# mLSTM steps on quarter tiles, eight projection tiles moved into Strassen pairs

**Trace summary.** One profiled execution on the slowest core, in us unless ns is written; L12 is line 12 of the kernel. 1 busy time (PEld: TensorE's weight loads), 2 busy tenths in 40 slices (PEclk: granted clock), 3 DMA queues, 4 the chain that ended last, 5 costly groups with the idle time before them and its releaser, 6 DMA issues.

```text
span 2074.9 us, 33269 instructions
## 1 busy us (share of the span) xinstructions
PE 2033.7 (98%) x12946; PEld 1883.0 (91%) x12946; DVE 1139.6 (55%) x1991; ACT 691.4 (33%) x1046; POOL 106.4 (5%) x193
## 2 busy tenths in 40 slices
PE   6899999999999999999999999999999999999998
PEld 3479999999999999999999999998999999987886
DVE  5877866666666644444444244343434777782224
ACT  5864333333333334343434312222222422232221
POOL 1001000000000000000000000000000100000000
PEclk9999999999999999999999999999999999999999
DMA  8982333433333361324231426262634566643223
GB/s 299 320 257 85 100 113 111 121 107 112 106 106 108 97 188 38 117 55 118 55 109 53 142 82 160 88 158 63 160 95 105 189 205 186 193 155 124 79 80 154
DMA packets 295005, 269.48 MB, mean 130 GB/s; under 512 B 17904, under 2 KB 243944, under 8 KB 292880
## 3 DMA queue, kind: packets, MB, share of 16 engines
q1 hardware_dynamic: 282272, 214.74, 35.6%
q0 software_dynamic: 12656, 53.68, 7.1%
HBM read 230.55 MB, written 37.82 MB: 129 GB/s over the span
## 4 chain that ended last, share of the span: by engine, by line
PE 91%; DVE 4%; ACT 1%; DMA 1%; issue 1%; SPq 0%; POOL 0%; DVEq 0%; POOLq 0%; ACTq 0%
PE bank L1844 27%; PE bank L1853 14%; PE bank L2127 10%; PE bank L1924 8%; PE bank L1917 8%; PE bank L1918 8%; PE bank L1755 3%; PE bank L1991 2%; PE bank L1818 2%; PE bank L2052 2%; PE bank L1799 2%; PE bank L2043 1%; PE bank L2054 1%; PE bank L1963 1%; DMA Y<-in_x_sample_dram 1%
## 5 line engine op out<-in xcount | busy, mean ns | idle before, releaser
L1844 PE MATMUL bank<-XH,WH 128*128 128x320 f32 x2048 | 478.3, 315 | 0.7 <-issue 0.7
L1844 PE MATMUL bank<-XL,WH 128*128 128x320 f32 x2048 | 466.4, 309 | 0.0
L785 ACT ACTIVATE WH<-RAW 128x1024 fp32r<-128x1024 f32 x158 | 167.3, 1059 | 786.0 <-PE bank L1853 654.8
L1100 DVE TENSOR_TENSOR WL<-RAW,WH 128x1024 fp32r<-128x1024 f32 x156 | 190.7, 1223 | 372.1 <-ACT WH L785 371.9
L1844 PEld LDWEIGHTS bank<-XH,WH 128*128 128x128 f32 x2048 | 340.4, 188 | 4.3 <-issue 2.9
L1844 PEld LDWEIGHTS bank<-XL,WH 128*128 128x128 f32 x2048 | 342.4, 188 | 0.0
L1853 PE MATMUL bank<-XH,WL 128*128 128x320 f32 x2048 | 326.1, 310 | 0.0
L1853 PEld LDWEIGHTS bank<-XH,WL 128*128 128x128 f32 x2048 | 305.7, 188 | 0.0
L901 ACT ACTIVATE WH<-RAW 128x1024 fp32r<-128x1024 f32 x137 | 145.2, 1060 | 269.5 <-PE bank L1924 213.2
L1301 DVE TENSOR_TENSOR WL<-RAW,WH 128x1024 fp32r<-128x1024 f32 x137 | 167.5, 1222 | 98.0 <-ACT WH L901 98.0
L1918 PE MATMUL bank<-XL,WH 128*128 128x320 f32 x504 | 148.7, 309 | 0.0
(11 more groups left out here) (256 smaller groups left out, 2898.6 us busy)
## 6 DMA issues: line engine op xcount, KB each, us to landing
RAW<-in_w_in_dram SPq DMA_DIRECT2D x170, 512.0 KB, 3.8
proj_dram<-OUTS POOLq DMA_DIRECT2D x92, 320.0 KB, 2.7
WORK<-in_w_ada_dram SPq DMA_DIRECT2D x54, 512.0 KB, 4.5
RAW<-in_w_ada_dram SPq DMA_DIRECT2D x42, 512.0 KB, 5.2
RAW<-in_w_out_dram SPq DMA_DIRECT2D x32, 512.0 KB, 3.8
WORK<-proj_dram SPq DMA_DIRECT2D x20, 640.0 KB, 4.6
WORK<-proj_dram POOLq DMA_DIRECT2D x32, 320.0 KB, 3.3
RAW<-in_w_proj_a_dram SPq DMA_DIRECT2D x16, 512.0 KB, 4.9
```

Source lines behind the costliest of these rows:

```text
L785: nc.scalar.activation(WH[:, w_slot(gs), :], RAW[:, slot, :], ACT.Copy).then_inc(hi_done, 1)
L1100: V.tensor_tensor(WL[:, w_slot(gs), :], RAW[:, gs % 4, :], WH[:, w_slot(gs), :].bitcast(F32), ALU.subtract).then_inc(lo_done, 1)
L1844: pe.matmul(banks[n][:, 0:HALF_TOK], wh[:, k, :], x[:, k0 + k, n * HALF_TOK:(n + 1) * HALF_TOK], start=(first and k == 0 and wi == 0), sto ...
```

**Starting point.**

| | us |
|---|---|
| median of 3 runs (2077.3 to 2078.32) | 2077.71 |
| profiled execution | 2076.5 |
| its span, first to last instruction | 2074.9 |
| PE busy | 2033.7 (98%) |
| DVE busy | 1139.6 (55%) |
| ACT busy | 691.4 (33%) |
| POOL busy | 106.4 (5%) |

**Reference program.**

```
u = rmsnorm(x, norm_pre_w) * (1 + scale) + shift
aq, ak, av, az, mq, mk, mv, mo, mz, mg, ga, gb = split(u @ w_in)
y_b = attention(aq, ak, av) * silu(az)          # 16 heads, 4 key heads
y_a, C, n, m = mlstm(mq, mk, mv, mo, mz, mg)    # 4 heads x 256, two directions
merged = sigmoid(ga) * (y_a @ w_proj_a) + sigmoid(gb) * (y_b @ w_proj_b)
y = x + gate * rmsnorm(merged @ w_out, norm_post_w)
```

**Change tried.** T_L1 moves from 46 to 54 and T_L2 from 66 to 74, so there are 25 pairs, still 20 tiles in L1, and 16 in L2: L2_TILES is 4. The pairs take over the columns of mq to mz that L1 had before, but four; L1 takes 16 of the merge gates' columns and those four; L2 takes the other 16.

In L2 every engine now counts quarters r = 0 to 15 in place of halves. On PE a half has 24 of its high matmuls in the first quarter, and the other 8 and the low ones in the second, and a step may stand ahead of either; the context's scores stand between the high and the low products of the half at r = 5. DVE makes the low split at the end of each second quarter, behind its step, where before it stood ahead of the step. The head's y comes at r = 14, in the last half of a head; before it came in the last but one. SP's loop over the heads is written out, and the state stores of a head come behind the weights of the next head's first tile. POOL waits for the variance ahead of the third tile's spill.

```diff
-T_PAIR, T_L1, T_L2, T_MERGE, T_OUT, T_END = 4, 46, 66, 90, 106, 122
+T_PAIR, T_L1, T_L2, T_MERGE, T_OUT, T_END = 4, 54, 74, 90, 106, 122
-L1_TILES, L2_TILES = 5, 6
+L1_TILES, L2_TILES = 5, 4
```

On SP:

```diff
-            with sp.Fori(0, 4) as h:
-                def states_out(r):
+            def states_out(h):
+                for r, there in enumerate((ml_upd, ml_cbd)):
+                    sp.wait_ge(there, h + 1)
...
+            for h in range(M_HEADS):
                 for k in range(L2_TILES):
-                    in_tile(T_L2 + k, L2_TILES * h, COL_MERGE + P * (8 + k) + L2_TILES * P * h)
+                    in_tile(T_L2 + L2_TILES * h + k, 0, COL_MERGE + P * (16 + L2_TILES * h + k))
+                    if k == 0 and h:
+                        states_out(h - 1)
                     if k == 1:
-                        head_loads()
-                sp.wait_ge(ml_upd, h + 1)
-                states_out(0)
-                sp.wait_ge(ml_cbd, h + 1)
-                states_out(1)
+                        head_loads(h)
+            states_out(M_HEADS - 1)
```

On POOL:

```diff
-                    spill(T_L2 + k, L2_TILES * h, RB_GA + 8 + k + L2_TILES * h)
                     if k == 2:
...
-                    if k == 3:
                         pool.wait_ge(ml_var, h + 1)
...
+                    spill(T_L2 + k, L2_TILES * h, RB_GB + k + L2_TILES * h)
```

On ACT:

```diff
-                for s in range(2 * L2_TILES):
-                    t, x = divmod(s, 2)
-                    hi(h, 2 * L2_TILES, 2 * T_L2 + s + 1)
-                    if x == 0:
-                        evac(L2_TILES * h, T_L2 + t - 1)
-                    if s == 2:
+                for r in range(4 * L2_TILES):
+                    s, part = divmod(r, 2)
+                    if part == 0:
+                        hi(h, 2 * L2_TILES, 2 * T_L2 + s + 1)
+                        if s % 2 == 0:
+                            evac(L2_TILES * h, T_L2 + s // 2 - 1)
+                    if r == 3:
                         decays()
                         inter()
-                    if s == 9:
+                    if r == 12:
```

On DVE, whose steps stand at r = 0, 2, 2, 4, 5, 7, 9, 11, 12, 13, 14:

```diff
-                for s in range(2 * L2_TILES):
-                    lo(h, 2 * L2_TILES, 2 * T_L2 + s + 1)
...
+                    if part:
+                        lo(h, 2 * L2_TILES, 2 * T_L2 + s + 1)
```

On PE, whose steps stand at r = 2, 4, 5, 7, 9, 11, 12, 14:

```diff
+                    if part == 0:
...
+                        pe.wait_ge(hi_done, 2 * L2_TILES * h + (2 * t + x + 1))
+                        high_products(banks, w, 8 * x, range(0, 6), x == 0)
+                    else:
+                        high_products(banks, w, 8 * x, range(6, 8), x == 0)
+                        if r == 5:
+                            pe.wait_ge(ml_p, h + 1)
+                            key_query(ab[0], slice(LAT, TOK), slice(LAT, TOK), P).then_inc(ml_sp, 1)
+                        pe.wait_ge(lo_done, 2 * L2_TILES * h + (2 * t + x + 1))
+                        low_products(banks, w, 8 * x, x == 1).then_inc(w_used, 1)
```

More of the change, by code:

```diff
@@ L545, in _ @@
                 for k in range(L1_TILES):
-                    col = COL_MERGE + P * (k + 2 * g) if k < 2 else COL_M + P * (28 + k - 2 + 3 * g)
+                    col = COL_MERGE + P * (k + 4 * g) if k < 4 else P * (RB_MZ + 4 + g)
                     in_tile(T_L1 + L1_TILES * g + k, 0, col)
@@ L559, in states_out @@
                         sp.dma_start(new_n[0, 0, r, h, cc * P:(cc + 1) * P].rearrange("(p o) -> p o", o=1),
[L560 to L580, removed]
@@ new lines, in states_out, with head_loads @@
+                                     CA[:, r, cc, MD:MD + 1]).then_inc(ml_state_out, 16)
+            def head_loads(h):
+                sp.wait_ge(yb_done, 10 * KV_HEADS + 1)
+                sp.wait_ge(kv_out, 32 * KV_HEADS + 16)
+                for i in range(2):
+                    sp.wait_ge(spilled[i], 16 * (T_L1 // 2))
+                sp.wait_ge(ml_ya, h + 1)
+                sp.wait_ge(ml_state_out, 128 * h + 16)
+                for dst, rb in ((MVT, RB_MV), (MK, RB_MK), (MQ, RB_MQ)):
+                    sp.dma_start(dst, proj[(2 * h + rb) * P:(2 * h + rb + 2) * P, :]
+                                 .rearrange("(c p) t -> p c t", p=P)).then_inc(ml_in, 16)
+                for r in range(2):
+                    sp.dma_start(RB[:, r, :], rrow[h + 4 * r, :].partition_broadcast(P)).then_inc(ml_in, 16)
+                    sp.dma_start(CA[:, r, :, 0:MD],
+                                 state_C[0, 0, r, h, :, :].rearrange("(c p) v -> p c v", p=P)).then_inc(ml_in, 16)
+                    for cc in range(2):
+                        sp.dma_start(CA[:, r, cc, MD:MD + 1],
+                                     state_n[0, 0, r, h, cc * P:(cc + 1) * P].rearrange("(p o) -> p o", o=1))\
+                            .then_inc(ml_in, 16)
@@ L716, in _ @@
                         nc.gpsimd.memset(VT[:, :, MD:MD + 1], 1.0).then_inc(ones_col, 1)
-                    spill(T_L1 + L1_TILES * g + k, 0, RB_GA + k + 2 * g if k < 2 else RB_MQ + 28 + k - 2 + 3 * g)
+                    spill(T_L1 + L1_TILES * g + k, 0, RB_GA + k + 4 * g if k < 4 else RB_MZ + 4 + g)
             def head_rows(rb, h):
@@ L1577, in statistics @@
                     V.tensor_scalar(MVAR[:, :, 1], MVAR[:, :, 1], EPS, None, ALU.add).then_inc(ml_var, 1)
-                for s in range(2 * L2_TILES):
-                    lo(h, 2 * L2_TILES, 2 * T_L2 + s + 1)
-                    if s == 0:
+                for r in range(4 * L2_TILES):
+                    s, part = divmod(r, 2)
+                    if r == 0:
                         small()
-                    if s == 1:
+                    if r == 2:
                         dve.wait_ge(ml_in, 16 * 11 * h + 16 * 11)
                         token_major()
-                    if s == 2:
                         dve.wait_ge(ml_vt, h + 1)
                         masked()
-                    if s == 3:
+                    if r == 4:
                         weigh()
-                    if s == 4:
+                    if r == 5:
                         dve.wait_ge(ml_s, h + 1)
@@ L1594, in _ @@
                         scaled_queries()
-                    if s == 5:
+                    if r == 7:
                         dve.wait_ge(ml_uf, h + 1)
@@ L1599, in _ @@
                         ins.then_inc(ml_ufd, 1)
-                    if s == 6:
+                    if r == 9:
                         dve.wait_ge(ml_ub, h + 1)
@@ L1612, in _ @@
                         ins.then_inc(ml_upd, 1)
-                    if s == 8:
+                    if r == 12:
                         dve.wait_ge(ml_cb, h + 1)
                         statistics()
-                    if s == 9:
+                    if r == 13:
                         dve.wait_ge(ml_rs, h + 1)
@@ L2080, in _ @@
                         read_out(0).then_inc(ml_uf, 1)
-                    if s == 6:
+                    if r == 9:
                         pe.wait_ge(ml_ufd, h + 1)
                         read_out(1).then_inc(ml_ub, 1)
-                    if s == 7:
+                    if r == 11:
                         pe.wait_ge(ml_ubd, h + 1)
-                        for r in range(2):
-                            pe.matmul(ab[r][:, 0:257], PP[:, r, :], VT[:, NB, :], start=True, stop=True)
+                        for d in range(2):
+                            pe.matmul(ab[d][:, 0:257], PP[:, d, :], VT[:, NB, :], start=True, stop=True)
                         state(0).then_inc(ml_up, 1)
-                    if s == 8:
+                    if r == 12:
                         pe.wait_ge(ml_upd, h + 1)
                         state(1).then_inc(ml_cb, 1)
-                    if s == 10:
+                    if r == 14:
                         pe.wait_ge(ml_h, h + 1)
```

16 lines of the change are left out of this document (8 added, 8 removed).

**Effect.** Slower: a run takes 1.0% more time than it did.

The changed kernel takes 2098.7 us (median of 4 runs, 2098.09 to 2099.92) against 2077.8 for the kernel before on the same chip (2077.3 to 2078.32). The ratio is 1.0102, 95% interval 1.009 to 1.0114. So the change makes the kernel 1% slower, by 20.9 us. The profiled execution took 2099.92 us, its span is 2098.3; against the profiled execution of before (span 2074.9) that is +23.4.

The account below looks back on a forecast made before the run. PE was taken to bound the pairs (busy 518.14 of 521.08 us) and the mLSTM stage (449.47 of 449.47). -14.1 + 0.4 + 24.5 + 9.2 + 3.4 = +23.4 on 2077.7 gave 2101 us, range 2078 to 2114.

Parts of the forecast that it names:

- four pairs more, 16 halves less: Pairs and mLSTM stage: a pair takes 24.63 us and replaces four halves of 7.05; four more pairs give -14.1 us.
- second state product: Inside each mLSTM head: PE waits 0.1 us for copies that DVE makes after two quotients; +0.4 us.
- transposes wait, heads 1 to 3: Between mLSTM heads: stores and then loads outlast the work between; PE stands 8.2 us before three heads' transposes; +24.5 us.
- merge: After the last head: weights queued behind its stores, then splits and y's low parts, delay the merge; +9.2 us.
- clock behind the waits of the heads: PE after the waits: half clock may cost 1.7 us; half of it, 0.85, taken four times; +3.4 us, bounds 0 to 6.8.
- Stores' end: SP's queue between heads: the eight state stores end 18.9 us after the first; y is ready after 13.5.
- Rival 1: Second four state stores don't queue behind the first; stores end after 14.7 us; +5.3, 2083 us; chance 0.16.
- Loads: Next head's eleven loads: 12.2 us from first issue to last landing; PE's transposes wait for all of them.
- rival 4: Crawling next weights push loads back 1 to 2 us more a head, and the clock falls; 2113 to 2120; chance 0.07.
- Rival 2: Stores are over before y, which alone releases the loads; waits 2.8 in three heads; -1.5, 2076 us; chance 0.10.
- turning point at a stores' end of 13.9: State stores between heads: if they end at 13.9 us after the first, the case turns from loss to gain.

Follow-up runs that it names:

- e1_no_n: The changed kernel without the sixteen column stores of the new n, so new_n is not written: 2083.5 us.
- e2_split_wait: The changed kernel with a head's eleven loads counted on four semaphores, so each user waits for its own; column stores kept: 2072.0 us.
- e3_split_row: The changed kernel with the loads on four semaphores and n transposed by PE and stored as 16 rows of 512 bytes: 2067.4 us.
- e6_before_row: The kernel before, without the change, with n stored as 16 rows of 512 bytes and the loads on four semaphores: 2077.9 us.
- e5_filler: The changed kernel with 42 unused matmuls on PE ahead of the wait for each head's loads: 2095.9 us.

**Why the prediction was right.**

It said 2101 us, 2078 to 2114, slower; measured 2098.7. The mechanism is the one it named: the stores outlast y and hold up the loads, and PE stands before the transposes and the merge. That the sum comes within 2.3 us is partly luck, for errors of both signs cancel. On the two profiled executions:

| term | forecast | measured |
|---|---|---|
| four pairs more, 16 halves less | -14.1 | -14.3 |
| second state product | +0.4 | +0.2 |
| transposes wait, heads 1 to 3 | +24.5 | +20.3 |
| merge | +9.2 | +7.1 |
| clock behind the waits of the heads | +3.4 (four places) | +6.9 (three) |
| start phase, same code | 0 | +2.7 |
| the rest | 0 | +0.5 |
| sum | +23.4 | +23.4 |

- **Pairs.** The same instruction of two pairs in a row:

```profile
441.40 1.33 PE L1927 MATMUL bank<-TW,WL 128*128 128x320 f32 x8
...
466.03 1.34 PE L1927 MATMUL bank<-TW,WL 128*128 128x320 f32 x8
```

 24.63 us, as in the earlier trace rows, and 619.61 - 521.08 is four times that: what else a pair issues did stay under PE.
- **Stores' end.** Forecast 18.9 us after the first store, measured 17.0, 15.5 and 15.7 (SP's first load, which waits for them). The 18.9, which the prediction calls measured, was read from the rate of all DMAs in the earlier trace rows, not from a landing, and with the second four stores 7.9 us behind the first; now they come 3.75 behind (1337.68 against 1333.93). Which of the two made it too long was not told apart. Rival 1, 14.7 us, was near in its number in two heads; but its 2083 us also took 12.2 us for the loads and 2 for the clock.
- **Loads.** Forecast 12.3 from the first issue to the transposes, measured 14.2, 14.2 and 13.8. The weight loads of 1339.5 and 1342.4 land only at about 1353 and 1355, among these loads, and POOL's spill goes out 1.8 us after the first load (1352.74). In size this is what rival 4 had, 1 to 2 us more a head, but its cause, the crawling weights, explains at most a part: in e1_no_n the weights had landed before, and the loads still took 13.2 to 13.9. (Rival 4's own terms, 1 to 2 us at four places and 3.4 more for the clock, make 2108 to 2112, not 2113 to 2120.) Stores and loads together are 31.2, 29.7 and 29.5 against the forecast's 31.2, and the transposes were due 23.4, not 23.0, after the first store: waits of 7.8, 6.3 and 6.1 where 8.2 stood.
- **Merge.** The first product of the merge and that of its second half on PE, and the low parts of y on DVE:

```profile
1635.89 0.87 PE L1847 MATMUL bank<-XH,WH 128*128 128x320 f32 x2 [4.88 <-DVE XL L1644]
...
1645.13 0.46 PE L1847 MATMUL bank<-XH,WH 128*128 128x320 f32 x2
```

```profile
1634.93 5.96 DVE L1644 TENSOR_TENSOR XL<-Y,XH 128x640 fp32r<-128x640 f32 x8
```

 PE waits 4.9 us, and the first half then takes 9.24 in place of 7.05. The weights landed 17.9 us after the head's first store (1614.68; issued 1620.26, 12.3 to land), not 21.1 as in the earlier trace rows: there the first merge load went out 10.0 us behind the first store, now 5.6, since the second four stores come sooner, and the forecast kept the old distance. In the first 4.4 us of that half the clock is at 0.50, which by itself is the 2.2 us lost; but at full clock DVE's eight low parts of y, 0.75 each, would have held PE too. The two were not told apart, and the 2.2 us stand with the merge. (The stage table in the section on the time before gives the merge from 1606.93; its first product starts at 1613.97. The prediction's terms use the latter.)
- **Clock.** The step that failed in size: 0.85 us at each of four places was taken as half of the 1.7 that the earlier trace rows bound; measured are 2.9, 2.1 and 1.8 at the three heads, where the forecast had 2.6 in all. Here PE had full work waiting, so the half clock was paid in full, and it lasted longer than one stretch of the earlier trace rows. With the merge's 2.2 it comes to as much as 9.1 us, above the forecast's upper bound of 6.8.
- **Start.** 215.22 us before and 217.88 after, with a mean granted clock of 0.98 and 0.97 and the same work: a difference between two executions (e2_split_wait, which has the change too, starts its pairs at 215.24). Without it the measured terms make 20.7, near the 20.9 by which the medians differ.
- **The rest.** A head that waits for nothing takes 84.7 to 84.9 us, not 84.2 (e3_split_row, and the 84.9 of the changed kernel); the 2 us of four heads stand in the rest, and the other stages give part of them back.
- **Rival 2** was tried as e1_no_n: with the stores over before y the forecast had 2076, measured 2083.5. It had 8.4 us for the waits, where 11.6 were measured, 3.8 for the merge, where 0.8 were, and nothing for the clock, which took 6.7; with these it makes 2083. So there was no turning point at a stores' end of 13.9: with y at 13.6, the loads at 13.2 to 13.9 and the clock's price, the stores' end alone could not have saved this order. The Trainium skill's fixed cost of about 2 us (DMA: Bandwidth & Descriptors, Latency and other measured facts), from which the prediction drew a time like this rival's, agrees with the stores of C (1.7 to 3.2) and with rows of 512 bytes (1.7), and not with the columns of 4 bytes, which make the eight take 15.5 to 17.0.

**What to carry to other kernels.**

When steps move closer together, write down for each transfer between them how much room it had, and recompute it: a transfer that was free in the old order (e6_before_row) can cost more than the whole gain in the new one. Let each user wait for its own loads alone, and don't send columns of 4 bytes to DRAM where other loads queue behind them; gathering them into rows cost nothing that shows here (e6_before_row). Where full work stands behind a stall on PE, add the low clock to it: here 1.5 to 2.9 us for each stall of 3.7 to 7.8 us.

**What the runs showed of the hardware.**

- With two KB in four stores of 128 x 4 bytes, beside 512 KB in four ordinary ones and the loads behind them, the DMA engines were 0.50 to 0.85 busy for 14 us at 48 to 60 GB/s; weight loads issued behind them take 10.5 to 13.5 us to land. Without the columns (e1_no_n) they take 3.7 to 4.3, and the median of the kernel's loads of this kind is 3.8. The Trainium skill (DMA: Bandwidth & Descriptors, Specifications) says that transfers under 512 bytes are read, modified and written; the runs show that the row store of e3_split_row lands in 1.7 us, not by which mechanism the columns are slow.
- Behind waits of 6.1 to 7.8 us TensorE stood at 1.2 GHz for 3.6 to 5.8 us of full work (from the rows of e5_filler's section: the stretches at 0.50, and the share of the next that its mean needs), behind the 3.7 to 4.2 us of e1_no_n for 3.0 to 5.3.
- Matmuls that compute nothing, laid into the waits, made a kernel faster, by 2.8 us in the medians.
